# A four-layer hybrid decoder: exponential ahead of the logarithm, and another choice of projections beside the first attention

## The edit

On ScalarE the logarithm of step t - 1 is issued behind the first exponential of step t and no longer at the end of step t - 1; this holds for all attentions. Beside the first attention the dense work is the squares and norms of half 1, its twelve convolution groups and v; q and k of half 1, c_v, c_u and the gating stand behind it, with c_v ahead of q and k, the gating's normalization behind q and k, and the c_u gelus behind that on ScalarE. `MM_FIRST` and the order of the weight slices of half 1 go with it. `in_rest` is split into `in_cv`, `in_cu`, `in_conv`, `in_sgu` and `gv_norm`; for all other layers and halves their order is that of before.

```diff
-            for g in (3, 4, 5, 6, 7, 8, 10, 9, 1, 2, 0) if (l, hf) == (0, 1) else (3, 4, 5, 6, 10, 9, 1, 2, 0, 7, 8):
+            for g in (1, 2, 0, 7, 8, 10, 3, 4, 5, 6, 9) if (l, hf) == (0, 1) else (3, 4, 5, 6, 10, 9, 1, 2, 0, 7, 8):
...
+    def first_groups():
+        for j in range(2):
+            for c in range(8):
+                yield ("sq", 0, j, c)
+            yield ("norm", 0, j)
+            for q in range(4):
+                yield ("xn", 0, j, q)
+        for j in range(2):
+            for oc in range(2):
+                for what in "chb":
+                    yield ("conv", what, j, oc)
+        for tb in range(8):
+            yield ("v", tb)
...
-        MM_FIRST = 16 * 2 + 2 * 8 + 8 * 3 + 16 * 9 + 8 * 16
+        MM_FIRST = 16 * 2 + 2 * 8 + 8 * 3 + 12 * 8 + 8 * 16
...
 # TensorE
+            def in_conv(l, hf, what, j, oc):
+                wv = weights("in", l, hf, {"c": 1, "h": 2, "b": 0}[what])
+                bk = bank_of(("conv", l, hf, what, j, oc), ({"c": "ctc", "h": "cg", "b": "ya"}[what], l, hf, j, oc))
+                w.wait_ge("xn", l, hf, 0, j, 3)
+                yield from xn_group(bk, wv, oc, j, "conv", l, hf, what, j, oc)
...
             def inproj(l, hf):
+                first = (l, hf) == (0, 1)
+                if first:
+                    in_cv(l, hf)
                 for _ in in_qk(l, hf, [0]):
                     pass
-                in_rest(l, hf)
-                for _ in in_v(l, hf, [0]):
-                    pass
+                if not first:
+                    in_cv(l, hf)
+                in_cu(l, hf)
+                for j in range(0 if first else 2):
+                    for oc in range(2):
+                        for what in "chb":
+                            for _ in in_conv(l, hf, what, j, oc):
+                                pass
+                    if j == 0:
+                        in_sgu(l, hf)
+                if first:
+                    in_sgu(l, hf)
+                else:
+                    for tb in range(8):
+                        for _ in in_v(l, hf, tb):
+                            pass
...
-            dense = itertools.chain(in_qk(0, 1, done), in_v(0, 1, done))
+            dense = in_first(done)
             attention(0, 0, dense, done, MM_FIRST)
             for _ in dense:
                 pass
-            in_rest(0, 1)
+            inproj(0, 1)
...
 # ScalarE
                 for _ in in_qk(l, hf, [0]):
                     pass
-                in_rest(l, hf)
...
+                if not first:
+                    in_cv(l, hf)
+                    in_cu(l, hf)
+                    gv_norm(l, hf)
...
+                else:
+                    gv_norm(l, hf)
+                    in_cu(l, hf)
...
                     if t < n:
                         exp_scores(t, 0)
+                    if 0 <= t - 1 < n:
+                        log_pairs(t - 1)
                     follow(t, 0)
                     if t < n:
                         exp_scores(t, 1)
...
                     if 0 <= t - 1 < n:
                         exp_sums(t - 1)
                     follow(t, 2)
-                    if t < n:
-                        log_pairs(t)
...
 # VectorE
             def inproj(l, hf):
+                first = (l, hf) == (0, 1)
                 for _ in in_qk(l, hf, [0]):
                     pass
-                in_rest(l, hf)
-                for _ in in_v(l, hf, [0]):
-                    pass
+                gv_norm(l, hf)
+                if first:
+                    in_sgu(l, hf)
...
```

More of the change, by code:

```diff
@@ L1 @@
 import contextlib
-import itertools
 import numpy as np
@@ L298, in gate_groups, with qk_groups @@
                             yield ("xn", 0, 0, q)
-    def qk_groups(l):
-        if l == 0:
+    def qk_groups(l, hf):
+        if (l, hf) == (0, 0):
             for c in range(8):
@@ L319, in qk_groups @@
                     prev = (j, g, oc)
-                    if j == 0:
+                    if j == 0 and (l, hf) != (0, 1):
                         if n < 2:
@@ L620, in in_qk @@
                 n = 0
-                for g in qk_groups(l):
+                for g in qk_groups(l, hf):
                     beside = len(ring["of"]) == 3
@@ L643, in in_qk, with in_v @@
                     done[0] += 1
-            def in_v(l, hf, done):
+            def in_v(l, hf, tb):
                 wv0 = weights("in", l, hf, 7)
                 wv1 = weights("in", l, hf, 8)
[L649 to L658, removed]
+                bk = bank_of(("v", l, hf, tb), ("vv" if tb % 2 == 0 else "va", l, hf, tb))
+                t0 = tb // 2 * 256 + tb % 2
+                w.wait_ge("xn", l, hf, 0, tb // 4, 3)
+                for q, wv in enumerate((wv0, wv1)):
+                    for kc in range(8):
+                        ins = e.matmul(bk[:, q * 256:(q + 1) * 256], XN[:, kc, t0:t0 + 255:2], wv[:, kc, :], start=kc == 0, stop=kc == 7)
+                        if q == 0 or kc < 7:
+                            yield
+                ins.then_inc(sems["mm"], up("mm", "v", l, hf, tb))
+                yield
@@ new lines, in in_conv, with in_first @@
+            def in_conv(l, hf, what, j, oc):
[3 more added lines that the diff above has]
+                yield from xn_group(bk, wv, oc, j, "conv", l, hf, what, j, oc)
+            def in_first(done):
+                for g in first_groups():
+                    if g[0] == "norm":
+                        yield from norm_group(0, 1, *g[1:])
+                    elif g[0] == "conv":
+                        yield from in_conv(0, 1, *g[1:])
+                    elif g[0] == "v":
+                        yield from in_v(0, 1, *g[1:])
+                    else:
+                        for _ in range(2 if g[0] == "sq" else 3):
+                            yield
@@ L659, in in_v, with in_cv @@
                     done[0] += 1
-            def in_rest(l, hf):
+            def in_cv(l, hf):
                 wv = weights("in", l, hf, 10)
@@ L671, in in_rest, with in_cu @@
                     ins.then_inc(sems["mm"], up("mm", "cv", l, hf, tb2))
+            def in_cu(l, hf):
                 wv = weights("in", l, hf, 9)
@@ L676, in in_rest @@
                             pass
[L677 to L682, removed]
-                            pass
-                        for _ in xn_group(bank_of(("conv", l, hf, "h", j, oc), ("cg", l, hf, j, oc)), wh, oc, j, "conv", l, hf, "h", j, oc):
-                            pass
[L686 to L700, removed]
@@ new lines, in in_sgu @@
+            def in_sgu(l, hf):
+                w.wait_ge("gvn", l, hf)
+                w.wait_ge("wm", l)
+                for tb2 in range(4):
+                    bk = bank_of(("sgu", l, hf, tb2), ("sgu", l, hf, tb2 * 2 + 1, 1))
+                    for t2 in range(2):
+                        tb = tb2 * 2 + t2
+                        for g in range(4):
+                            gp, gh = g // 2, g % 2
+                            kw = {"tile_position": (0, 64)} if gh == 1 else {}
+                            ins = e.matmul(bk[gh * 64:(gh + 1) * 64, (t2 * 2 + gp) * 128:(t2 * 2 + gp + 1) * 128],
+                                           gvb[:, tb * 256 + g * 64: tb * 256 + (g + 1) * 64], wmT[:, g, :], start=True, stop=True, **kw)
+                    ins.then_inc(sems["mm"], up("mm", "sgu", l, hf, tb2))
@@ L897, in in_qk @@
                 n = 0
-                qk = [g[1:] for g in qk_groups(l) if g[0] == "qk"]
-                for g in qk_groups(l):
+                qk = [g[1:] for g in qk_groups(l, hf) if g[0] == "qk"]
+                for g in qk_groups(l, hf):
                     if g[0] == "sq":
@@ L930, in in_qk, with in_v, in_conv, in_first @@
                     yield
[L932 to L936, removed]
+            def in_v(l, hf, tb):
+                if tb % 2 == 1:
+                    w.wait_ge("mm", "v", l, hf, tb)
+                    e.copy(V[:, hf * 8 + tb, :], banks_of["v", l, hf, tb]).then_inc(sems["va"], up("va", l, hf, tb))
+            def in_conv(l, hf, j, oc):
+                n = j * 2 + oc
+                if n >= 2:
+                    w.wait_ge("cg", l, hf, (n - 2) // 2, n % 2)
+                else:
+                    w.wait_ge("mm", "norm", l, hf, 0, 1)
+                w.wait_ge("mm", "conv", l, hf, "c", j, oc)
+                e.copy(CT[:, n % 2, :], banks_of["conv", l, hf, "c", j, oc]).then_inc(sems["ctc"], up("ctc", l, hf, j, oc))
+            def in_first(done):
+                for g in first_groups():
+                    if g[0] == "sq":
+                        square(0, 1, *g[1:])
+                    elif g[0] == "norm":
+                        norm_end(0, 1, *g[1:])
+                    elif g[0] == "conv" and g[1] == "c":
+                        in_conv(0, 1, *g[2:])
+                    elif g[0] == "v":
+                        in_v(0, 1, *g[1:])
                     done[0] += 1
                     yield
-            def in_rest(l, hf):
```

(117 more changed lines are left out.)

## The computation

```python
for i in range(DEPTH):                               # DEPTH 4, x (8, 2048, 1024)
    hn = rms_norm(h, norm1_g[i])
    proj = hn @ w_in[i]                              # 1024 -> 2816
    a_b, a_c, a_h, q, k, v, c_u, c_v = jnp.split(proj, split_idx, axis=-1)
    y_a = a_b * short_conv(a_c * a_h, conv_w[i])     # width 256, 3 taps
    q = rms_norm(q, q_norm_g[i]); k = rms_norm(k, k_norm_g[i])   # per head, 8 x 64
    y_b = stick_breaking_attention(q, k, v)          # width 512, causal
    y_c = spatial_gating(gelu(c_u), gelu(c_v), sgu_norm_g[i], sgu_w[i], sgu_b[i])
    h = h + concat([y_a, y_b, y_c]) @ w_out[i]
    f = square(relu(rms_norm(h, norm2_g[i]) @ w_ff1[i]))
    h = h + f @ w_ff2[i]
    h = h + sigmoid(rms_norm(h, norm3_g[i]) @ w_ple_gate[i]) * (p[i] @ w_ple_proj[i])

# attention of a block of queries, z = q k / 8:
    log_rem = where(causal, log_sigmoid(-z), 0)
    suffix  = cumsum(log_rem, reverse=True) - log_rem
    weights = where(causal, exp(log_sigmoid(z) + suffix), 0)
```

## The kernel as it stood

| what | value |
|---|---|
| time, median of 3 (lowest to highest) | 4092.41 us (4088.61 to 4093.28) |
| the profiled execution's own time, and its span | 4093.69 us, 4092.1 us |
| PE, DVE, ACT busy, share of the span | 92%, 67%, 53% |
| 150 to 300 us, PE / DVE / ACT busy of each 50 us | 31.1 / 31.0 / 27.2; 30.7 / 20.6 / 22.1; 29.3 / 21.1 / 24.1 |
| granted TensorE clock in those three | 0.70, 0.71, 0.81 |
| 500 to 560 us, PE / DVE / ACT busy of 60 us, clock | 57.0 / 52.9 / 43.6, 1.00 |
| scores L740 in the whole run: idle before, of that released by ACT e L988 | 129.5 us, 117.2 us |
| ACT e L988 x640, mean of one | 933 ns |
| DVE e L1235 x320, u L1241 x320, e L1248 x640, mean of one | 1118, 1119, 1113 ns |

### Its profile

The page is one execution under the profiler, slowest core; times in us unless marked ns, Lnnn a source line. Parts: engine busy times, 40 slices in busy tenths (PEclk is TensorE's granted clock), DMA queues, the critical chain, the costliest instruction groups (busy, mean ns, idle before and its releaser), DMA issues.

```text
span 4092.1 us, 57649 instructions; the slowest of 8 cores (4080.3 to 4092.1 us)
## 1 busy us (share of the span) xinstructions
PE 3767.7 (92%) x18729; PEld 1668.7 (41%) x19072; DVE 2730.0 (67%) x3472; ACT 2164.8 (53%) x2988; POOL 369.1 (9%) x429
## 2 busy tenths in 40 slices
PE   6658899999999999999999989999999998999899
PEld 3324333344444433345444533334444453334344
DVE  3646888666565788865755688866756568796424
ACT  4444667564346475754544566656445556573312
POOL 1000000101111000011011100001011110001110
PEclk9778999999999999999999999999999999999999
DMA  8313333586559433366455833448445853346655
GB/s 152 67 21 37 38 46 42 65 146 68 57 64 153 57 42 47 42 103 117 58 62 73 150 38 46 52 52 158 56 55 62 154 67 40 46 51 100 113 70 99
DMA packets 468927, 303.54 MB, mean 74 GB/s; under 512 B 7968, under 2 KB 427040, under 8 KB 468640
## 3 DMA queue, kind: packets, MB, share of 16 engines
q0 software_dynamic: 428816, 222.62, 44.9%
q1 hardware_dynamic: 39824, 77.21, 6.5%
HBM read 488.84 MB, written 33.55 MB: 128 GB/s over the span
## 4 chain that ended last, share of the span: by engine, by line
PE 68%; DVE 14%; ACT 10%; issue 6%; DMA 1%; ACTq 0%; DVEq 0%; SPq 0%
PE PS L537 32%; PE PS L592 15%; ACT e L988 7%; DVE xn L1073 4%; DVE e L1235 4%; PE PS L740 4%; DVE u L1241 3%; PE PS L654 3%; PE PS L778 2%; PE PS L571 2%; PE PS L755 2%; PE PS L744 2%; PE PS L548 2%; PE PS L765 2%; DVE e L1248 1%
## 5 line engine op out<-in xcount | busy, mean ns | idle before, releaser
L537 PE MATMUL PS<-xn,W 128*128 128x512 bf16 x6993 | 1679.0, 384 | 87.3 <-DVE qy L1133 28.1
L537 PEld LDWEIGHTS PS<-xn,W 128*128 128x128 bf16 x7168 | 690.3, 99 | 909.4 <-issue 163.6
L592 PE MATMUL PS<-f,W 128*128 128x512 bf16 x3997 | 928.3, 379 | 10.5 <-issue 5.4
L988 ACT ACTIVATE e<-PS 128x1024 f32<-128x1024 f32 (+1 forms) x640 | 597.0, 933 | 412.7 <-PE PS L744 276.4
L1248 DVE TENSOR_TENSOR e<-e,dm 128x1024 bf16<-128x1024 f32 (+1 forms) x640 | 685.5, 1113 | 73.9 <-ACT dm L1005 73.7
L1235 DVE SCALAR_TENSOR_TENSOR e<-e 128x1024 f32<-128x1024 f32 (+1 forms) x320 | 357.9, 1118 | 368.6 <-ACT e L988 368.2
L592 PEld LDWEIGHTS PS<-f,W 128*128 128x128 bf16 x4096 | 387.2, 98 | 470.9 <-issue 41.6
L1079 DVE TENSOR_TENSOR h<-h,PS 128x512 f32<-128x512 f32 x384 | 257.5, 683 | 295.4 <-PE PS L592 223.8
L1099 DVE TENSOR_TENSOR f<-FT 128x512 bf16<-128x512 f32 x512 | 342.0, 687 | 150.6 <-ACT FT L879 150.5
L441 POOL DMA_DIRECT2D W<-w_ff x256 | 223.9, 876 | 2423.0 <-PE PS L537 1191.1
L1005 ACT ACTIVATE dm<-PS 128x1024 bf16<-128x1024 f32 (+1 forms) x320 | 300.4, 939 | 254.6 <-PE PS L755 251.4
(11 more groups left out here) (75 smaller groups left out, 2552.9 us busy)
## 6 DMA issues: line engine op xcount, KB each, us to landing
W<-w_ff POOLq DMA_DIRECT2D x256, 512.0 KB, 7.1
W<-w_in POOLq DMA_DIRECT2D x88, 512.0 KB, 10.3
hd<-h SPq DMA_DIRECT2D x12, 2048.0 KB, 12.7
h<-hd SPq DMA_DIRECT2D x12, 2048.0 KB, 18.9
W<-w_out POOLq DMA_DIRECT2D x32, 512.0 KB, 8.2
W<-w_ple_gate POOLq DMA_DIRECT2D x32, 512.0 KB, 11.8
h<-x SPq DMA_DIRECT2D x7, 2048.0 KB, 16.4
out<-h SPq DMA_DIRECT2D x16, 512.0 KB, 2.8
```

What stands on the lines that cost most here:

```text
L537: ins = e.matmul(bk, wv[:, i, oc * 128:(oc + 1) * 128], XN[:, i, js(j)], start=i == 0, stop=i == 7)
L592: ins = e.matmul(bk, wv[:, i % 8, (o % 2) * 128:(o % 2 + 1) * 128], F[:, i, js(j)], start=i == 0, stop=i == 15)
L988: e.activation(out=e_of(t, r)[:, :, c0:512], in_=PS[:, 0:2, c0:512], func=AF.Exp).then_inc(sems["ez"], up("ez", l, hf, t, r))
```

## Forecast, written ahead of the run

The prediction took VectorE to bound a step beside the first attention, at 6.1 us or about 7 with gaps. Its terms summed as 4092 - 55 + 14 - 60 = 3991, say 3995 us, range 3950 to 4050.

## On the chip

Faster: a run takes 2.9% less time than it did.

The change made the kernel faster: the ratio to the kernel before is 0.9712 (95% interval 0.9684 to 0.9741), with executions of 3973.48 and 3974.04 us against 4088.61 to 4093.28 us before, with a median of 4092.41. Executions in which the cores of one die ran longer at a lower clock are left out of every number here.

A forecast was written before the change was run, and what follows sets the result against it.

The forecast's parts named there:

- The first attention: First 24-step attention: with q and k chains gone, steps of about 7 us instead of 9.4; 55 us off.
- VectorE's 4.8 us a step of attention work: Beside the opening attention: two pair terms of 1.24 us and two products of 1.13 us in each step.
- the 30 forecast: VectorE beside the opening attention: normalization, convolution and v add about 30 us over 24 steps.
- Behind the first attention: Stretch of 43 us after the opening attention: becomes 57 with sixteen q and k groups and late gating; 14 us back.
- The order in the later attentions: Nearly all in 56-step attentions: scores' wait for exponentials goes, 97 us left, VectorE holds some back; 60 us off.
- The fear of a slower kernel: All attentions: logarithm between exponentials delays the second and pair terms about 1 us; about 4115 us; slower 0.05.

## Looking back

### Why the prediction was right, and where its terms were off

**The main cause.** The largest part of the gain is the first attention, 217.4 us down to 141.1, and its cause is that the q and k chains no longer stand between its steps. The prediction named this too. A q or k group kept its PSUM bank through a square, a logarithm and an exponential on ScalarE and a scaling on VectorE, each in a queue that also held attention work. TensorE's next group needed that bank, so TensorE stood, and with it everything behind in its queue: 48.8 us of waits before, no line of it after. Four runs show that the choice of projections does it. With the change's choice alone (convolution and v beside it, q and k behind) and the old ScalarE order, the first attention took 158.8 us; with the new order alone and the old choice it took 214.1. With the new order and q and k alone beside it, and so with less dense work than in the changed kernel, it still took 201.4. With the changed kernel and 48 more operations on ScalarE, which bring its work to nearly that of before (113.1 us busy, 116.2 before) but on which nothing on TensorE or VectorE waits, it took 147.1.

The waits are not the whole of the 76 us. In the profiled stage TensorE's idle time fell from 82.0 to 42.1 us, and its busy time from 135.0 to 98.9. The first, 40 us, is the chains' 48.8 us less what other waits grew by. Of the second, 36 us, an estimate: the trace records 41 fewer matmuls (526 and not 567), which are some 8 us at the 0.19 us that one took after. The other 28 are then matmuls that ran faster, 0.19 and not 0.24 us on average, as the granted clock rose from 0.75 to 0.85; with levels of 1.2 and 2.4 GHz this means that TensorE was at the lower one for about 109 of the 217 us before and about 42 of the 141 after. The clock goes with the choice of projections: it was 0.74 with the new order alone and with q and k alone, 0.81 with the change's choice alone, and 0.86 with the extra ScalarE work on top of the change. The prediction had no term for it. Whether it rose because the chains' waits were gone was not tried by itself.

The Trainium skill, "TensorE: Matmul & The Clock Gate", section "Architectural detail: the array is 16× 32×32, not 1× 128×128", calls ScalarE's and VectorE's queues strict first in, first out, and says that TensorE can pull weight loads ahead of matmuls. The trace of the run with the order alone agrees: a logarithm for k whose input was ready at 208.45 us started at 210.09, behind three other ScalarE operations, and TensorE stood 3.96 us for one bank with the next scores behind in its queue.

**The first attention was mis-sized.** The prediction took 55 us off there, from steps of about 7 us: VectorE's work of 6.1 us a step as the limit, and 0.9 for gaps. 76.3 us went. From the first score to the first matmul behind the stage, as the prediction counted, it took 152 us (123 to 275), so 6.3 us a step. The term that was wrong is VectorE's 4.8 us a step of attention work. It took every pair term as 1.24 us and every product as 1.13, but a third of the steps (8 of 24) are the first of a block and work at half width. By form, VectorE from 123 to 275 us after:

```profile
L1334 DVE TENSOR_TENSOR e<-e,dm 128x1024 bf16<-128x1024 f32 x32 | 37.7, 1219 | 2.2 <-ACT dm L1073 2.2
L1327 DVE TENSOR_TENSOR u<-e 128x1024 f32<-128x1024 f32 x16 | 19.6, 1225 | 1.7
L1321 DVE SCALAR_TENSOR_TENSOR e<-e 128x1024 f32<-128x1024 f32 x16 | 19.6, 1222 | 11.4 <-ACT e L1056 11.4
...
L1334 DVE TENSOR_TENSOR e<-e,dm 128x512 bf16<-128x512 f32 x16 | 10.3, 684 | 0.3 <-ACT dm L1073 0.3
L1327 DVE TENSOR_TENSOR u<-e 128x512 f32<-128x512 f32 x8 | 5.5, 692 | 0.8
L1321 DVE SCALAR_TENSOR_TENSOR e<-e 128x512 f32<-128x512 f32 x8 | 5.5, 685 | 8.9 <-ACT e L1056 8.9
```

These sum to 98.2 us, 4.1 a step, and VectorE's whole work there is 126.3 us, 5.3 a step. The attention work is 17 us less than the 115 of the forecast (4.8 x 24); the rest, 28 us, is near the 30 forecast, and so are the gaps, 1.1 us a step. With VectorE busy 83% of these 152 us, it is the nearest limit, as forecast.

**What the order does in the first attention.** The prediction counted 20.0 us of waits for the exponential there and did not split the 55 us between the two parts of the change. They do not add: the order was worth 3.3 us with the chains in place (217.4 to 214.1) and 17.7 us without them (158.8 to 141.1). With the chains there, most of the wait taken from the scores (20.0 to 10.1 us) came back as longer waits for banks, 55.1 us against 48.8. Without them the scores' wait is 51.2 us in the old order and 18.5 in the new, and 14.1 us of waits for the logarithm come in with it.

**Behind the first attention** the step was right in mechanism: 14 us were forecast to be given back, by sixteen q and k groups of 1.90 us that now have no attention beside them, and by a gating chain that starts late. From last to next score 13.3 were. From the first c_v matmul, as the prediction counted, 43 us became 53.8 on the profiled cores (275.32 to 329.08 us) and not 57: the matmuls took 46 us, as forecast, but the next score came 7.6 us behind them and not some 10. The chain in order of time shows the late gating, between the last q and k exponential and the first scores of the next attention:

```profile
315.79 0.64 ACT f L969
...
317.19 1.23 DVE f L1266
...
318.51 2.30 DVE sst L1268
...
321.54 2.30 DVE f L1272
...
324.09 0.43 PE PS L723 x8
...
326.94 1.90 DVE yc L1282 x7
...
329.08 0.40 PE PS L782 x2
```

**The order in the later attentions** was right in mechanism and near in size. The scores' wait for an exponential that stood behind the logarithm went, and each 56-step attention fell by 15.7 to 18.4 us, 67.5 in all, 66.5 with the order alone and nothing (+0.9) without it. 60 us were forecast for the whole of the later part. Net it was 53.5, because 7.6 us came back in the 24-step attentions and 6.4 in the stretches between. VectorE held back less than was feared: of the 24.7 us that scores waited in one 56-step attention 15.7 to 18.4 were won, and what remains in one is single waits of 4.5 and 1.2 us for VectorE and of 2.6 us for the logarithm.

**The fear of a slower kernel**, that the logarithm between the two exponentials delays the pair terms and VectorE cannot take it up, did not come true where TensorE is full. The second exponential does start behind the logarithm, but the first one starts earlier by more: in the steps of before, between 559 and 570 us, the second exponential started 2.9 and 2.7 us behind the first scores, and 2.4 us in both steps of after between 504 and 513 us. The first pair term started 4.0 and 3.8 us behind them before, and 3.5 us after.

The Trainium skill, "ScalarE: Activation LUTs", section "Table sets: the hidden batching unit", has the logarithm and the exponential in one table set, so swapping them loads no table. The trace agrees: in the 56-step attentions L1066 and L1056 follow each other without a load, and ScalarE has only two more instructions than before (2990 against 2988); both are table loads of 1.28 us, and they come from the gelus of the second half in the first layer, of which c_v's now stand ahead of q and k and c_u's behind the gating's exponential.

The sum of the prediction, -55 + 14 - 60, came out as -76.3 + 13.3 - 53.5: two errors, 21 and 6.5 us, partly against each other, so the time of 3974 us is 21 us under the 3995 forecast, inside its range. That the sum came this near is in part luck, as the errors offset each other and the clock had no term in it.

### What to carry to other kernels

Work that is dealt out between the steps of a stage in which no engine is full should be chosen by how long it holds the buffer that the next piece needs, and through how many in-order queues, before it is chosen by its size: 296 places of convolution and v took 141.1 us where 216 places of q and k took 201.4. In an in-order queue, put ahead what another engine already waits for (the first exponential), and behind it what still waits for its own input (the logarithm); look at where the queue idles with such a wait just ahead of a ready instruction. When a gain is bounded by the busy time of an engine, sum it by form, since a VectorE operation of a half-width step took 0.69 and not 1.22 us.

### What was not expected of the hardware

The three later 24-step attentions, in which TensorE is full and no score waited, became 2.4 to 2.6 us longer in the changed kernel. Two steps of this can be told apart, since in the kernel before with the new ScalarE order alone the eight cores fall into two groups in the second-layer one: 262.9 us on five cores and 264.6 on three, where all eight of before had 262.0. In that run a core of the first group and one of the second, from some 30 us behind the first score, in stretches of 30 us:

```profile
947.00:977.00 30.00, 25.65 (x130) 10.60 (x127) 24.61 (x35) 17.12 (x26) 1.75 (x2) 1.00 0.45 52
977.00:1007.00 30.00, 30.00 (x148) 13.03 (x149) 21.91 (x27) 15.91 (x24) 3.52 (x4) 1.00 0.57 72
```

```profile
949.00:979.00 30.00, 25.64 (x129) 10.66 (x128) 24.60 (x34) 17.13 (x26) 1.75 (x2) 1.00 0.43 52
979.00:1009.00 30.00, 30.00 (x142) 12.66 (x140) 20.34 (x26) 14.69 (x23) 3.52 (x4) 0.94 0.59 71
```

Both cores have the same idle time in the first stretch, where TensorE waits for the normalization: 2.2 us in one wait on each of the two, where a core of before waited 1.6, which is most of the first 0.9 us. In the second group the granted clock then falls to 0.94 in the next 30 us, which is 1.8 us of that stretch (30 x 0.06) and agrees with the 1.7 us between the groups. So where a wait had grown by under a microsecond, some cores lost twice as much again to the lower of the clock's two levels, 1.2 and 2.4 GHz. In the changed kernel all eight cores took 264.6 us there, and no core of before did. That the longer wait brings the lower clock is argued from this and not shown, and what decides between the cores was not tried.
